# MLA attention: the next head's query projection and rotary turn issued at a head's first query tile instead of its second

### Which function is being tuned?

```python
def mla_attend(q_nope, q_rope, k_nope, k_rope, v, q_pos, k_pos):
    scale = (MLA_NOPE + MLA_ROPE) ** -0.5
    ...
        s = (jnp.einsum('bqhd,bkhd->bhqk', qn, k_nope) + jnp.einsum('bqhd,bkd->bhqk', qr, k_rope)).astype(jnp.float32)
        mask = (qp // CHUNK)[:, None] >= k_chunk[None, :]
        p = jax.nn.softmax(jnp.where(mask, s * scale, -jnp.inf), axis=-1).astype(v.dtype)
        return jnp.einsum('bhqk,bkhd->bqhd', p, v)

def mla_mixer(h, q_pos, past_ckv, past_kr, w_in, q_nw, w_uq, kv_nw, w_ukv, w_out):
    ...
    q = (rmsnorm(cq, q_nw) @ w_uq).reshape(B, L, MLA_H, MLA_NOPE + MLA_ROPE)
    q_nope, q_rope = q[..., :MLA_NOPE], rope(q[..., MLA_NOPE:], q_pos)
    ...
    kv = (ckv_all @ w_ukv).reshape(B, ckv_all.shape[1], MLA_H, MLA_NOPE + MLA_V)
    o = mla_attend(q_nope, q_rope, kv[..., :MLA_NOPE], kr_all, kv[..., MLA_NOPE:], q_pos, k_pos)
    return o.reshape(B, L, MLA_H * MLA_V) @ w_out, ckv, kr
```

### What was edited?

The query product of head h + 1, and the two halves of reading it out, move from the step t = 1 of head h to the step t = 0, in the programs of TensorE, ScalarE and VectorE alike. At t = 0 they stand behind the scores, exponential, maximum of tile 2 and the normalising of tile 1, and ahead of the transposes of tile 0. No operation is added or taken away.

```diff
@@ tensor
                     if i + 2 < steps:
                         scores(i + 2)
-                    if t == 1 and h + 1 < MH:
+                    if t == 0 and h + 1 < MH:
                         queries_of(h + 1)
                     if t == 3 and h % 2 == 0 and h + 2 < MH:
                         keys_of(h // 2 + 1)
```

### Where does the old version spend its time?

The page is one execution under the profiler, slowest core; times in us unless marked ns, Lnnn a source line. Parts: engine busy times, 40 slices in busy tenths (PEclk is TensorE's granted clock), DMA queues, the critical chain, the costliest instruction groups (busy, mean ns, idle before and its releaser), DMA issues. The chain is left out here.

```text
span 2478.8 us, 33421 instructions
## 1 busy us (share of the span) xinstructions
PE 2004.9 (81%) x13432; PEld 1656.1 (67%) x13432; DVE 1588.8 (64%) x1740; ACT 1291.4 (52%) x1421; POOL 240.9 (10%) x324
## 2 busy tenths in 40 slices
PE   2689786675847999999995388888749999999990
PEld 1679784665846888888884244556738888888870
DVE  0345106554657898989884515665468888888874
ACT  1233612223125777777773343433237777777763
POOL 0113220210001101011110000000010101010100
PEclk6789898887877999999998589989869999999995
DMA  9167550001236999999995531002448999999964
GB/s 336 40 242 285 195 201 7 6 6 70 99 118 227 366 369 373 374 378 379 366 363 190 189 131 38 1 1 88 152 157 328 369 365 367 365 368 371 369 238 172
DMA packets 160044, 561.26 MB, mean 226 GB/s; under 512 B 33757, under 2 KB 39930, under 8 KB 126738
## 3 DMA queue, kind: packets, MB, share of 16 engines
q1 hardware_dynamic: 137938, 538.78, 58.8%
q0 software_dynamic: 21952, 20.32, 2.4%
HBM read 557.58 MB, written 50.70 MB: 245 GB/s over the span
## 5 line engine op out<-in xcount | busy, mean ns | idle before, releaser
L2004 DVE TENSOR_TENSOR ex_wl<-ring,ex_wh 128x2048 fp32r<-128x2048 f32 x384 | 867.8, 2289 | 110.7 <-ACT ex_wh L1959 110.7
L1959 ACT CAST ex_wh<-ring 128x2048 fp32r<-128x2048 f32 x384 | 712.6, 1908 | 0.0
L240 PE MATMUL ex_p<-ex_wh,ex_xh 128*128 128x512 f32 x1024 | 414.1, 404 | 8.3 <-DVE ex_xl L2009 8.3
L240 PE MATMUL ex_p<-ex_wl,ex_xh 128*128 128x512 f32 x1024 | 402.3, 393 | 0.0
L240 PE MATMUL ex_p<-ex_wh,ex_xl 128*128 128x512 f32 x1024 | 401.3, 392 | 0.0
L240 PEld LDWEIGHTS ex_p<-ex_wh,ex_xh 128*128 128x128 f32 x1024 | 194.3, 190 | 45.9 <-DVE ex_xl L2009 9.9
L240 PEld LDWEIGHTS ex_p<-ex_wl,ex_xh 128*128 128x128 f32 x1024 | 193.8, 189 | 42.7
L240 PEld LDWEIGHTS ex_p<-ex_wh,ex_xl 128*128 128x128 f32 x1024 | 194.5, 190 | 36.7
L240 PE MATMUL ex_py<-ex_wh,ex_gh 128*128 128x512 f32 x512 | 199.4, 389 | 2.8 <-DVE ex_gl L2025 2.8
L240 PE MATMUL ex_py<-ex_wl,ex_gh 128*128 128x512 f32 x512 | 199.7, 390 | 0.0
L240 PE MATMUL ex_py<-ex_wh,ex_gl 128*128 128x512 f32 x512 | 199.2, 389 | 0.0
(11 more groups left out here) (417 smaller groups left out, 3642.7 us busy)
## 6 DMA issues: line engine op xcount, KB each, us to landing
ring<-in_moe_w SPq DMA_DIRECT2D x384, 1024.0 KB, 7.2
ring<-in_ada_w SPq DMA_DIRECT2D x24, 2048.0 KB, 11.8
ring<-in_ab_w_in SPq DMA_DIRECT2D x7, 2048.0 KB, 9.7
mod<-mod SPq DMA_DIRECT2D x16, 512.0 KB, 7.7
cb_y<-yrow SPq DMA_DIRECT2D x16, 512.0 KB, 9.7
xres<-x SPq DMA_DIRECT2D x12, 512.0 KB, 3.2
x<-xres SPq DMA_DIRECT2D x12, 512.0 KB, 9.4
ring<-in_ab_w_out SPq DMA_DIRECT2D x2, 2048.0 KB, 11.4
```

The lines of the kernel that those rows point to most:

```text
L240: ins = nc.tensor.matmul(out, a, b, start=first and n + m == 0, stop=last and n == len(terms) - 1 and m == 2)
L1959: nc.scalar.copy(part(wh, u), g.view(base + u)).then_inc(hi_ready, 1)
L2004: nc.vector.tensor_tensor(part(wl, u), g.view(base + u), part(wh, u).bitcast(F32), ALU.subtract).then_inc(lo_ready, 1)
```

### How long did it take before?

| | before |
|---|---|
| time, median of 3 runs | 2477.68 us (2475.37 to 2478.95) |
| the profiled execution: its own time, span | 2480.65 us, 2478.8 us |
| mean granted clock of TensorE over the span | 0.896 |
| busy over the span: PE, DVE, ACT | 2004.9, 1588.8, 1291.4 us |
| in the attention, 1520 to 1600 us: PE, DVE, ACT busy | 69.67, 50.07, 33.70 of 80 us |
| granted clock in the same stretch | 0.91 |

### Faster or slower?

The kernel needs nearly the same time, 0.25% less.

| | before | after |
|---|---|---|
| time, median of 20 runs | 2479.6 us (2475.37 to 2487.33) | 2474.2 us (2469.77 to 2483.02) |
| ratio, 95% interval | | 0.9975 [0.9966, 0.9984] |
| span of the profiled execution | 2478.8 us | 2470.9 us |
| the attention in it, first key product to last value product | 203.6 us (1497.87 to 1701.5) | 196.8 us (1496.84 to 1693.62) |

Faster by 5 to 6 us, half of what was forecast. In the profiled executions the attention is 6.8 us shorter; the remaining 1.1 us of the spans' difference lies ahead of it, where both kernels are the same.

A forecast was written before the change was run, and what follows sets the result against it. The attention was taken as bound by waits ending on TensorE in each pair of heads, its order interlocked with VectorE's. 9.7 - 2 + 4 gave about 11.5 us off: 2466 us, between 2457 and 2476.

The forecast's parts named there:

- The wait behind the key copies: Odd head's first tile, seven pairs: the query product fills TensorE's 1.38 us idle; 9.7 us off the path.
- The later wait at odd heads: Odd heads, TensorE idling 1.48 and 0.56 us around VectorE's turning: stays, losing 0.3 us a head, 2 us in seven.
- The second full wait of 1.1 us: Odd heads: the earlier turning might cost about 1.1 us more waiting each; part of the slower case, chance 0.09.
- the way to slower: Odd heads: extra wait and half-clock stretch, seven times 2.7, 19 us against 9.7; about 2487 us, slower at 0.09.
- The size of both together: Seven pairs of heads: 9.7 us gained at the first wait less 2 us lost at odd heads.
- the even heads' move: Even heads: the values product covers the turning before and after; the sum had no term for it.
- The clock: Attention, some 18% at half clock: a third of that goes with the first wait, 4 us more gained.
- A half-clock stretch for each odd head: Odd heads: the earlier turning might bring half clock costing 1.6 us each; part of the slower case, chance 0.09.

### Why was the prediction right in its direction and wrong in its size?

The main cause of the outcome: at the full clock the change takes 1.57 us off each pair of heads, about 11 us in the seven pairs, and the clock of TensorE took back a third of it by the traces and somewhat over half by the medians. In the profiled executions the attention went from 203.6 to 196.8 us, 6.8 us less. With the waits of TensorE filled by throwaway products, so that the clock stayed at 1.00 through the body of the attention, it went from 193.6 to 182.8 us, 10.7 us less. So the falls of the clock that the fills removed had cost 10.1 us before the change and 13.9 us after it.

By the medians of the whole kernel the clock took 7.0 us of the gain instead of 3.9: 2479.6 and 2474.2 us without the fills are 5.4 us apart, 2466.8 and 2454.4 us with them 12.4 us. These medians also hold what happens outside the attention: the code behind it is the same in all the kernels that were run, and took from 773.5 to 783.3 us in their profiled executions. The filled change has four runs only, from 2452.0 to 2466.0 us.

Point by point:

1. The wait behind the key copies. It was said that the query product would fill the 1.38 us in which TensorE waits for the odd head's first tile, since it needs the copied keys alone. It did: the product starts when the copies end, and the wait is gone. The move at odd heads alone shortened a pair from 23.02 to 21.67 us when the waits of both kernels were filled; that half holds nearly all of the gain.

2. The later wait at odd heads, where TensorE waits until VectorE has turned the rotary rows. A loss of 0.3 us a head was estimated from the longer chain behind the turning. By PE's idle time 1.27 and 0.56 us became one wait of 2.10 us, 0.27 us more. At the full clock the interval from an odd head's query product to the next even head's grew by 0.10 us, from 9.45 to 9.55 us. The second full wait of 1.1 us, which was named as the way to slower, did not come.

3. The size of both together. 9.7 - 2, or 1.1 us a pair, was forecast, and 1.57 us was measured. The interval from an even head's query product to the odd head's, which holds the first wait, went from 13.57 to 11.89 us at the full clock: 1.68 us. Of the surplus, 0.2 us is the loss at odd heads that stayed smaller, and 0.22 us is the even heads' move, for which the forecast had nothing. What these 0.22 us consist of is not shown.

4. The clock. This is the step that failed. It was said that with the first wait gone a third of the time at half clock would go too, 4 us to the good; the clock took 3.9 us in the attention of the profiled executions instead, and 7 us by the medians. The forecast took from a mean clock of 0.91 that 18% of the attention, held to be 190 us long, runs at half, which is 34 us; it was 31 us of 203.6, so the starting point was near. But it rose to 38 us, where two thirds of 34, some 23, were expected. The mean granted clock of the attention fell from 0.93 to 0.90, and over all runs the median clock of the whole span fell from 0.896 to 0.8935. The forecast let the falls go with the waits. They don't: the change cut TensorE's idle time in the attention from 31 to 25 us, and the time at half grew. With the move at odd heads alone, which idles less than the kernel before as well, the clock was 0.85 and the gain was gone altogether (2483.2 us). A half-clock stretch for each odd head, the other part of the way to slower that was named, was thus the right one to fear; it came in part: in the profiled execution five of the seven waits of 2.10 us at odd heads were followed, within 2 us, by 3 to 7 us at half clock.

That 5 to 6 us of the gain were left is in part luck: the waits were worth 3 us more than the sum had for them, which made up for a part of what the clock took.

What time at half clock costs here can be worked out from the runs. In the attention of the profiled executions the filling took 24 us at half from the kernel before and 10.1 us of time, and 31 us at half from the changed kernel and 13.9 us of time: 0.42 and 0.45 us for each microsecond at half. The moves at odd heads and at even heads alone give 0.43 and 0.45. The whole kernel agrees: twice (1 - median clock) times the median span is 515 us at half before and 486 us filled, 30 us for 12.7 us of time, and 527 and 478 us for the change, 48 us for 19.8 us. The Trainium skill, "TensorE: Matmul & The Clock Gate", section Terms, takes the penalty as half of the time at half rate. The runs come near it and stay a little below, at 0.41 to 0.45.

The same price explains the halves. The move at even heads alone was slower by 0.22%, though with the waits filled it saves 0.22 us a pair: its attention had 38 us at half against 31, took 206.4 us against 203.6, and with the waits filled 192.6 against 193.6. One thing stays open. The traces don't show why one wait of 2.10 us ends in half clock and the next one of 2.10 us does not, nor why the odd heads' move alone lost the clock in every pair.

### What carries over to other kernels?

Where TensorE waits often for a microsecond or two, price a reordering in two terms: the waits at the full clock, which added up cleanly here, and the clock, whose sign could not be read from the sum of the idle time. A forecast for such a change should leave room for the case in which the clock takes back half of the gain or, as with half of this change, all of it. To tell the terms apart, fill the waits with throwaway products that a later write covers; the periods of the trace at the full clock then show the one, and what the filling saves of the stage's length in the trace shows the other, free of what varies in the stages around it.

### What did the runs show of the hardware that was not expected?

Throwaway work made the kernel faster: two products of 512 columns in a wait of 2.10 us, in eight of the sixteen heads, brought the changed kernel from 2474.2 to 2454.4 us, more than three times what the change itself brought. The idle times among which the clock fell to half were short. In the body of the attention none was longer than 2.11 us, and still TensorE ran at 0.50 for 3 to 10 us at a time while it was almost fully busy; with 0.2 to 0.3 us of idle time left in their place, or none, it stayed at 1.00. The Trainium skill, "TensorE: Matmul & The Clock Gate", section "A second HAM failure mode: psum-queue depth-cycling", tells of a kernel whose short idle times between groups of matmuls made the clock swing between its two levels, at a price in throughput; these traces show the same, with 0.50 and 1.00 as the two levels and a price of 10 to 25 us in the attention.
